# Hybrid decoder layer on 8 cores: weight copies beside the x steps, none awaited before the attention ends; state stores awaited in the main block; last down projection by row block

### What is the reference?

```
h = rms_norm(x, norm1_g); proj = h @ w_in            # q | k | v | u | gates
attn_out = sliding-window attention of q, k, v (window 128, sinks, partial rotary)
ssm_out, hr, hi = S5 scan of u, then z * sigmoid(z @ w_glu + b_glu), z = gelu(y)
merged = sigmoid(g1) * (attn_out @ w_branch_attn) + sigmoid(g2) * (ssm_out @ w_branch_ssm)
x = x + merged @ w_out
h2 = rms_norm(x, norm2_g)
x = x + (silu(h2 @ w_ffn_gate) * (h2 @ w_ffn_up)) @ w_ffn_down
y = rms_norm(x, norm_f_g)
```

### Which lines change?

1. In the SSM block casts 0 to 5 are issued two by two after `b_part(1)`, `b_part(2)` and `b_part(3)`, casts 6 to 13 after the `c_part`s, and 14 to 19 after the load of `wqk`, with no wait.
2. SP's waits for the final state stores (`h_out`, `smp_out`) move from the SSM block's end to the start of `main_sp`.
3. In main POOL issues casts 20 to 23 with no wait, 24 to 27 with no wait after `row_norm` of block 1, and 28 to 39 in three paced groups after the first x tiles.
4. The stores `kws` and `vws` of the sample's rows move from POOL to SP, behind its first eight weight loads, and the loads of `g2t` and `gft` (the gains of the second and the last norm) from SP's start to behind these stores.
5. The last down projection (ti = 3, hf = 1) runs by row block: 22 products gather in one PSUM bank, DVE adds once per row block, and `y_row` of a row block follows the addition of the next.

```
             for q in range(1, 4):
                 ...
                 b_part(q)
+                cast(e, 2 * q - 2); cast(e, 2 * q - 1)
             for q in range(4):
                 c_part(q)
-                cast(e, 2 * q); cast(e, 2 * q + 1)
+                cast(e, 2 * q + 6); cast(e, 2 * q + 7)
...
-            for n in range(8, 16):
+            for n in range(14, 20):
                 cast(e, n)
-            paced_casts(e, 16); paced_casts(e, 18)
...
         def main_sp(e):
-            for dst, src in ((g2t, g2b), (gft, gfb)):
-                e.dma_start(out=dst, in_=src).then_inc(S["const2_in"], 16)
+            e.wait_ge(S["h_out"], 32)
+            e.wait_ge(S["smp_out"], 32)
             for n, key in enumerate(wkeys):
+                if n == 8:
+                    e.wait_ge(S["kwin_f"], mk["kwin_smp"])
+                    (the stores kws and vws, the loads of g2t and gft)
...
-            paced_casts(e, 20); paced_casts(e, 22)
-            paced_casts(e, 24); paced_casts(e, 26)
-            e.wait_ge(S["kwin_f"], mk["kwin_smp"])
-            (the stores kws and vws)
+            for n in range(20, 24):
+                cast(e, n)
             for j in range(4):
                 row_norm(j, 0)
                 row_norm(j, 1)
                 ...
-                elif j < 3:
-                    paced_casts(e, 26 + 2 * j)
+                if j == 1:
+                    for n in range(24, 28):
+                        cast(e, n)
...
-            paced_casts(e, 32); paced_casts(e, 34); paced_casts(e, 36); paced_casts(e, 38)
+            for n in range(28, 40, 2):
+                paced_casts(e, n)
...
+            def last_down(e, ti):
+                for (g0, rows, j) in tsubs(ti):
+                    key = ("d", ti, 1, 2, j)
+                    ps = ps_open(e, key)
+                    for fc in range(NFT):
+                        wd = w_ready(e, ("fd", ti, 1, fc // 4)).rearrange("p (k c) -> p k c", c=512)
+                        ins = e.matmul(ps[0:rows, :], lhsT=hT[:, fc, j * 128:j * 128 + rows], rhs=wd[:, fc % 4, :], start=(fc == 0), stop=(fc == NFT - 1))
+                    ins.then_inc(ps_sem(key), 1)
```

More of the change, by code:

```diff
@@ L425, in ssm_sp @@
             e.dma_start(out=sims_o, in_=hni).then_inc(S["smp_out"], 16)
-            e.wait_ge(S["h_out"], 32)
-            e.wait_ge(S["smp_out"], 32)
         mark.cq = {q: 6 * q + 6 for q in range(4)}
@@ L1403, in build @@
             for hf in range(2):
-                for fgp in range(3):
+                if (ti, hf) == (3, 1):
                     for (g0, rows, j) in tsubs(ti):
-                        dense(("d", ti, hf, fgp, j))
+                        dense(("d", ti, hf, 2, j))
+                else:
+                    for fgp in range(3):
+                        for (g0, rows, j) in tsubs(ti):
+                            dense(("d", ti, hf, fgp, j))
         mk = {}
         def main_sp(e):
-            for dst, src in ((g2t, g2b), (gft, gfb)):
-                e.dma_start(out=dst, in_=src).then_inc(S["const2_in"], 16)
+            e.wait_ge(S["h_out"], 32)
+            e.wait_ge(S["smp_out"], 32)
             for n, key in enumerate(wkeys):
+                if n == 8:
+                    e.wait_ge(S["kwin_f"], mk["kwin_smp"])
+                    e.dma_start(out=kws_o[:, 127, :], in_=kvf2[0][0:NS, 0:128]).then_inc(S["smp_kv"], 16)
+                    e.dma_start(out=vws_o[:, 127, :], in_=kvf2[0][0:NS, 128:256]).then_inc(S["smp_kv"], 16)
+                    for dst, src in ((g2t, g2b), (gft, gfb)):
+                        e.dma_start(out=dst, in_=src).then_inc(S["const2_in"], 16)
                 if n < 50:
@@ L1708, in Dn @@
                 for hf in range(2):
-                    for fgp in range(3):
+                    for fgp in (range(3) if (ti, hf) != (3, 1) else [2]):
                         for (g0, rows, j) in tsubs(ti):
@@ L1712, in Dn @@
                             e.wait_ge(S["xn2"], mk["T2", ti, j])
-                            if fgp:
+                            if fgp and (ti, hf) != (3, 1):
                                 e.wait_ge(S["down"], mk["down", ti, hf, fgp - 1, j])
@@ L1717, in Dn @@
                             freed["d", ti, hf, fgp, j] = ("down", count["down"])
+                            if (ti, hf) == (3, 1) and j:
+                                y_row(3, j - 1)
+                if ti == 3:
+                    y_row(3, 4)
             def y_row(ti, j):
@@ L1759, in main_dve @@
                 Dn(ti)
-            for (g0, rows, j) in tsubs(3):
-                y_row(3, j)
         def squares_done(e):
@@ L2156, in F @@
                                     scores(4 * ti + 4 + b)
+            def last_down(e, ti):
+                for (g0, rows, j) in tsubs(ti):
+                    key = ("d", ti, 1, 2, j)
[4 more added lines that the diff above has]
+                    ins.then_inc(ps_sem(key), 1)
             def Dn(ti):
                 for hf in range(2):
+                    if (ti, hf) == (3, 1):
+                        last_down(e, ti)
+                        continue
                     for fgp in range(3):
@@ L2212, in build @@
                 for g in range(6):
-                    wfree["fd", ti, hf, g] = bank_count(("d", ti, hf, g // 2, sl))
+                    wfree["fd", ti, hf, g] = bank_count(("d", ti, hf, 2 if (ti, hf) == (3, 1) else g // 2, sl))
             for fg in range(11):
```

2 lines of the change are left out of this document (removed).

### What did one profiled run look like?

One profiled execution on the slowest core, in us unless ns is written; L12 is line 12 of the kernel. 1 busy time (PEld: TensorE's weight loads), 2 busy tenths in 40 slices (PEclk: granted clock), 3 DMA queues, 4 the chain that ended last, 5 costly groups with the idle time before them and its releaser, 6 DMA issues.

```text
span 1300.9 us, 21414 instructions; the slowest of 8 cores (1288.5 to 1300.9 us)
## 1 busy us (share of the span) xinstructions
PE 1031.6 (79%) x6486; PEld 565.4 (43%) x6486; DVE 671.9 (52%) x1318; ACT 522.7 (40%) x1099; POOL 236.4 (18%) x201
## 2 busy tenths in 40 slices
PE   2868764470634948999999999999999989789993
PEld 1445433340412414444444544444544448368841
DVE  4892379960333334565455556455555445334443
ACT  4877732260535414443063644044654133222102
POOL 0587473200125010122010112010021101000000
PEclk9899886795756988999999999999999999889997
DMA  8433535997964996498487343766243348134412
GB/s 239 144 98 113 101 66 85 153 126 107 219 107 92 192 185 180 103 171 219 134 251 200 122 128 120 190 220 201 102 131 116 127 162 245 49 129 134 153 57 67
DMA packets 56590, 186.67 MB, mean 143 GB/s; under 512 B 12160, under 2 KB 18464, under 8 KB 55296
## 3 DMA queue, kind: packets, MB, share of 16 engines
q1 hardware_dynamic: 42944, 128.86, 32.9%
q0 software_dynamic: 13536, 56.43, 25.0%
HBM read 204.85 MB, written 37.03 MB: 186 GB/s over the span
## 4 chain that ended last, share of the span: by engine, by line
PE 47%; DMA 8%; DVE 7%; issue 5%; ACT 4%; POOL 3%; DVEq 0%; ACTq 0%; POOLq 0%; SPq 0%
PE ps L2148 14%; PE ps L2168 12%; PE ps L2109 10%; PE ps L2126 4%; DMA arena<-wcast 4%; DMA wcast<-wst 3%; PE vv L1992 2%; DVE arena L1573 2%; POOL arena L1438 2%; ACT arena L1852 2%; DVE arena L1584 1%; DMA vws<-arena 1%; ACT arena L1941 1%; PE vv L2011 1%; PE ps L1982 1%
## 5 line engine op out<-in xcount | busy, mean ns | idle before, releaser
L2148 PE MATMUL ps<-arena 128*128 128x512 bf16 (+1 forms) x1760 | 316.5, 340 | 0.7 <-ACT arena L1902 0.7
L2148 PEld LDWEIGHTS ps<-arena 128*128 128x128 bf16 x1760 | 171.1, 99 | 131.7 <-issue 4.6
L2168 PE MATMUL ps<-arena 128*128 128x512 bf16 (+1 forms) x748 | 163.2, 379 | 0.0
L2109 PE MATMUL ps<-arena 128*128 128x512 bf16 (+1 forms) x800 | 150.5, 345 | 13.3 <-ACT arena L1871 6.7
L1927 ACT ACTIVATE arena<-ps 128x512 f32<-128x512 f32 (+1 forms) x110 | 56.7, 515 | 168.8 <-PE ps L2148 165.7
L1716 DVE SCALAR_TENSOR_TENSOR arena<-ps,arena 128x512 f32<-128x512 f32 (+1 forms) x102 | 70.4, 691 | 90.7 <-PE ps L2168 90.5
L2109 PEld LDWEIGHTS ps<-arena 128*128 128x128 bf16 x800 | 79.2, 100 | 79.0 <-issue 19.8
L2168 PEld LDWEIGHTS ps<-arena 128*128 128x128 bf16 (+1 forms) x748 | 71.9, 97 | 90.4 <-issue 4.7
L1438 POOL TENSOR_TENSOR arena<-arena 128x1024 bf16<-128x1024 f32 x32 | 60.4, 1895 | 273.8 <-DVE arena L1586 273.8
L1688 DVE SCALAR_TENSOR_TENSOR arena<-arena,ps 128x512 f32<-128x512 f32 (+1 forms) x110 | 64.2, 584 | 85.0 <-ACT arena L1927 82.9
L1692 DVE TENSOR_TENSOR arena<-ps,arena 128x512 bf16<-128x512 f32 (+1 forms) x110 | 64.7, 588 | 63.0 <-PE ps L2148 55.0
(11 more groups left out here) (247 smaller groups left out, 1465.6 us busy)
## 6 DMA issues: line engine op xcount, KB each, us to landing
arena<-wcast SPq DMA_DIRECT2D x192, 512.0 KB, 4.7
wcast<-wst POOLq DMA_DIRECT2D x48, 512.0 KB, 16.1
arena<-xo POOLq DMA_DIRECT2D x32, 512.0 KB, 10.5
y<-arena POOLq DMA_DIRECT2D x16, 512.0 KB, 4.7
arena<-xp SPq DMA_DIRECT2D x14, 512.0 KB, 4.9
arena<-xo SPq DMA_DIRECT2D x13, 512.0 KB, 4.2
arena<-w_u SPq DMA_DIRECT2D x1, 2048.0 KB, 12.5
arena<-kd SPq DMA_DIRECT2D x8, 256.0 KB, 11.8
```

What stands on the lines that cost most here:

```text
L2109: ins = e.matmul(ps[:, 0:n], lhsT=w[:, kc, dc], rhs=x[:, kc, c0:c0 + n], start=(kc == 0), stop=(kc == nk - 1))
L2148: ins = e.matmul(ps[:, 0:n], lhsT=w[:, kc, ff * 128:(ff + 1) * 128], rhs=h2T[:, kc, lc:lc + n], start=(kc == 0), stop=(kc == 7))
L2168: ins = e.matmul(ps[0:rows, :], lhsT=hT[:, fgp * 8 + kc, j * 128:j * 128 + rows], rhs=wd[kc // 4][:, kc % 4, :], start=(kc == 0), stop=(kc ...
```

### How long did it take before?

| | us |
|---|---|
| median of 3 runs (lowest, highest) | 1301.83 (1300.93, 1304.98) |
| the profiled execution | 1302.52 |
| its span on the slowest core (core 5) | 1300.9 |
| spans of the other cores | 1288.5 to 1299.4 |
| TensorE busy in the span | 1031.6 (79%) |
| VectorE (DVE), ScalarE (ACT), GpSimd (POOL) busy | 671.9, 522.7, 236.4 |
| mean granted TensorE clock, core 5 | 0.905 |

### Faster or slower?

Run time went down by 3.4%.

The changed kernel took 1257.92 us (median of 4 runs, 1257.12 to 1258.64), the kernel before 1302.82 beside it: ratio 0.9655, 95% interval 0.9637 to 0.9673. Forecast were 1255 and a range of 1243 to 1272. The profiled execution took 1258.64 us with a span of 1257.1 on core 4. In some executions the cores of one die show a lower granted clock and take longer; the ratios leave these out.

A forecast was written before the change was run, and what follows sets the result against it. TensorE was taken to bound 500 to 1250 us, waits the time ahead, the longest POOL's for weight copies. 1302.5 - 27.8 + 2 - 11.2 - 4 - 6 = 1255.5, less 0.7 against the median: 1255, range 1243 to 1272.

The forecast's parts named there:

- Block end: End of the SSM block: six copies instead of twelve behind wqk, 4.54 us each, let main start 27.8 us earlier.
- x steps: SSM x steps: three new pairs of copies beside the x loads cost 2 us, bounds 0 to 9.
- Rival A: SSM x steps: the early copies starve them, costing about 14 us in place of 2; time 1267, chance 0.10.
- Attention: Attention of tile 0: row_norm of blocks 0 and 1 without POOL's waits for copies and stores, 11.2 us earlier.
- the 5.3 for the stores: Attention of tile 0: row_norm of block 1 gains 5.3 us more without POOL's wait for vws behind four copies.
- M and O: First M and O: O's weight load, rid of the x loads beside it, gains 4 us (-8 to +4).
- Rival B: First O and F: the third group of copies starves both, O's wait stays; time 1277, chance 0.10.
- Tail: Kernel end: by row block, one addition and two rows of y follow the last matmul; 6 us less.
- Rival C: Block end: main does not wait for the copies and starts 8 us earlier; time 1247, chance 0.06.
- D: TensorE from 500 to 1250 us: a lower granted clock makes the kernel slower, 1319 at 0.90; chance 0.04.

The follow-up runs named there:

- e1: The changed kernel with the weight copies ahead of main back in their old places, twelve behind wqk, still without waits; ratio 0.9841 to the kernel before.
- e6: The changed kernel with some copies ahead of main moved between the c_parts, none behind b_part(3), five behind wqk; ratio 0.9586 to the kernel before.
- e2: The changed kernel with the stores kws and vws back on POOL behind casts 20 to 23, state-store waits on POOL too; ratio 0.9688 to the kernel before.
- e11: The changed kernel with casts 20 to 27 all at main's start, unwaited, and the two small stores behind them on POOL; ratio 0.9743 to the kernel before.
- e8: The changed kernel with casts 24 to 31 unwaited behind row_norm of blocks 1 and 2, then two paced groups, not three; ratio 0.9742 to the kernel before.
- e5: The changed kernel with casts 24 to 35 unwaited behind row_norm of blocks 0 to 2, no copies beside the first M; ratio 0.9752 to the kernel before.
- e4: The changed kernel with the last down projection by groups and all five rows of y at the end, as before; ratio 0.9759 to the kernel before.
- e3: The changed kernel with casts 24 to 27 back ahead of row_norm of block 0, where POOL waits for 20 to 23; ratio 0.9703 to the kernel before.
- e9: The changed kernel with the next x loads ahead of the residual rows, no copies beside M, casts 32 to 39 behind later x loads; 1238.87 us, ratio 0.9547.

### Why the prediction held, and where it did not

- **Block end, -27.8: -29.4.** The price per copy stood (4.54 forecast, 4.6 in e1), and the block end holds for the copies as forecast. The 1.6 over is about what the waits themselves were worth in e1 (1.7); the step gave them no value.
- **x steps, +2: +3.0 by the two traces, 3.9 to 5.5 by e1 against its neighbours.** The mechanism held: ACT waited 3.88 in 50 to 100, but that delay was gone at the 22nd square (0.5 us late), as the hiding behind DVE has it; the 6.46 for a load beside the third pair was the exposed one, and 3.8 of it are left at the last square (table under e6). The size was off: the term was 2. The bounds, 0 to 9, held it. Rival A, +14, did not come.
- **Attention, -11.2: -9.2.** The term that was mis-sized is the second, the 5.3 for the stores. In the median core `row_norm` of block 0 ends 5.7 us earlier than before (51.8 to 46.1 us into main; forecast 5.9), that of block 1 9.2 earlier (67.7 to 58.5), and M 9.2: the stores gave 3.5. The forecast was read on core 5, where block 1 ended 69.0 us into main, 1.3 later than in the median core. On that core block 1 ends 11.0 earlier, close to the sum, but M only 9.6; why the stretch behind block 1 got longer there stays open. The reason given for fast stores, that casts 20 to 23 are over 33 us into main, was wrong: the last of them lands 40.8 to 44.7 us into main, and `vws` close to it on SP as on POOL (e2). The stores came in time, 1.8 to 5.8 us ahead of POOL by core, because casts 24 to 27 no longer stood ahead of them (e11); to the move to SP itself no run gives a price.
- **M and O, -4: -5.5.** The size lies within the bounds, the mechanism was half seen. The forecast's own place held: O's wait for weights fell from 17.0 to 12.9 us in the median core, 4.1; the other 1.4 lie in M and were not forecast. That loads crawl beside copies is right (32.5 against 6.5 us). The rule of the Trainium skill (DMA: Bandwidth & Descriptors, section Queues, rings and completion order), by which a DMA engine goes round the queues packet by packet, agrees with it. That the x loads behind a group are what the change took away from O was not shown: e8, made for it, brought O's wait back but ran into ACT's. Missed was that POOL's x loads, behind copies in one queue, can stop M through ACT's order of work (e5).
- **Rival B** (F starved by the third group) did not come: O to F stayed at 30.8 us.
- **Tail, -6: -6.1**, and 6.5 in e4. `ys` goes out 4.8 us after the last matmul, forecast 4.4.
- **Not forecast:** F to the last matmul, -3.2 in the median. It is no effect of the change: in e2, e3, e6, e8 and e11, which have the same last tiles, the median is 753.4 to 753.9, as in the kernel before (754.0). Its stages agree to 0.5 us but the last tile's O: by core 33.1 to 39.2 us before and 33.1 to 39.0 after, median 36.1 and 34.0. This length goes with the clock that TensorE was granted there: 33.1 us at 0.98 to 0.99, some 36 at 0.89, 39 at 0.81, in both traces. On core 4 after the change O's matmuls run in four stretches; the clock is 1.00 (2.4 GHz) in the first and means of 0.76, 0.68 and 0.81 of it in the others, on core 0 it is 1.00 in all four. TensorE waits 2.6 to 3.0 us for DVE between them on both cores, so what picks the core stays open. Which core draws the long O sets much of the spread of spans.
- **The sum** came within 3 us of the time partly by luck: the misses of the terms (+1.0 and +2.0 against -1.6 and -1.5) nearly cancel.
- **Rival C** fell (45.27 us on POOL without a written wait), and **D** did: the granted clock from 500 on is 0.98 as before.

### What carries over to other kernels?

Ask of a wait on a DMA whether the wait or the queue ahead of it costs: here taking the waits away was worth 1.7 and 2.2 us, taking copies out from ahead of what others need was worth 27.7 and 9.5. Two waits ahead of the same consumer need not add: with the stores behind the copies, the wait for the copies cost block 1 nothing more (64.0 us into main without it, 63.9 with it). A wait that a trace shows is not yet a loss: follow it to the next point where the engines meet (the 3.88 us of ACT were gone two squares later). And when bulk copies are moved, list what else is served in order by that queue: with copies moved ahead of M, M to O took 6 us more (e5) or 18 us less (e9), depending on whether the next x loads stood behind them.

### What did the runs show of the hardware?

The 8 KB store `vws` landed 0.3 to 0.4 us after the last copy ahead of it on POOL's queue, on every core of three kernels (before, e2, e11). On the slowest cores it took 13.3 us behind the rest of four copies (e2) and 31.4 behind eight (e11). On SP's queue, with copies out on POOL's, it took 8.0 us on the changed kernel's slowest core and landed, by core, from 1.6 us before to 0.2 after the last of these copies. The block end held main back until 1.8 us after POOL's last copy had landed, with no wait written, on every core of three kernels (before, after, e1). A 512 KB weight load on SP's queue took 6.5 us (median of twelve) with x loads beside it and 32.5 beside copies on POOL's queue, five times as long. The last tile's O, the same work on every core, took 33.1 us at a granted clock of 0.99 of 2.4 GHz and 39.2 at 0.81.
